# Squares of two norms kept apart, six of eight added in pairs before TensorE sums them

**Trace summary.** How to read it: one execution, slowest core, us unless ns; L and a number is a source line. 1 busy time by engine, 2 the same in 40 slices (tenths; PEclk the granted TensorE clock), 3 DMA queues, 4 the chain that set the end, 5 groups by cost and what they waited for, 6 DMA issues and landing times.

```text
span 941.7 us, 17930 instructions
## 1 busy us (share of the span) xinstructions
PE 918.1 (97%) x6249; PEld 834.5 (89%) x6249; DVE 710.9 (75%) x1382; ACT 547.4 (58%) x1091; POOL 67.7 (7%) x76
## 2 busy tenths in 40 slices
PE   6999999999999999989999999999899999999997
PEld 5999998888899999988888888889788888888886
DVE  4899767888866566698888887567987888888652
ACT  5694466665644456676665655446666665655442
POOL 1037310000000010000000000001600000000000
PEclk9999999999999999999999999999999999999999
DMA  9443535766666637502666665665520666666661
GB/s 235 122 119 113 157 113 145 206 189 179 182 197 185 196 93 222 147 1 85 185 197 186 194 192 174 184 190 151 155 70 2 177 190 193 189 190 186 185 185 46
DMA packets 275603, 148.50 MB, mean 158 GB/s; under 512 B 5993, under 2 KB 273242, under 8 KB 275546
## 3 DMA queue, kind: packets, MB, share of 16 engines
q1 hardware_dynamic: 274618, 146.02, 53.9%
q0 software_dynamic: 608, 1.52, 0.6%
q10 hardware_dynamic: 320, 0.20, 0.1%
HBM read 146.39 MB, written 1.06 MB: 157 GB/s over the span
## 4 chain that ended last, share of the span: by engine, by line
PE 70%; issue 20%; DVE 5%; ACT 3%; DMA 1%; POOL 0%; ACTq 0%; POOLq 0%; DVEq 0%
PE bank L515 25%; PE bank L514 11%; PE bank L498 9%; PE bank L499 9%; PE bank L500 9%; PE bank L505 1%; PE bank L517 1%; DVE wlo L1703 1%; PE bank L525 1%; PE bank L949 1%; DMA un<-in_pre_mix_norm 1%; PE bank L573 1%; DVE un L2216 0%; PE bank L614 0%; DVE x L2234 0%
## 5 line engine op out<-in xcount | busy, mean ns | idle before, releaser
L515 PE MATMUL bank<-x,whi 128*128 128x512 f32 x1177 | 404.5, 396 | 0.0
L514 PE MATMUL bank<-x,wlo 128*128 128x256 f32 x1036 | 290.4, 280 | 0.4 <-DVE x L2178 0.4
L1703 DVE TENSOR_TENSOR wlo<-raw,whi 128x1024 fp32r<-128x1024 f32 (+3 forms) x184 | 205.9, 1135 | 72.6 <-ACT whi L1242 72.6
L515 PEld LDWEIGHTS bank<-x,whi 128*128 128x128 f32 x1177 | 211.3, 188 | 39.7
L1242 ACT CAST whi<-raw 128x1024 fp32r<-128x1024 f32 (+3 forms) x184 | 175.2, 964 | 56.9 <-PE bank L500 34.2
L514 PEld LDWEIGHTS bank<-x,wlo 128*128 128x128 f32 x1036 | 195.4, 189 | 7.2 <-DVE x L2178 1.0
L1854 DVE TENSOR_TENSOR wlo<-raw,whi 128x1024 fp32r<-128x1024 f32 x108 | 131.9, 1221 | 24.0 <-ACT whi L1331 24.0
L498 PE MATMUL bank<-x,whi 128*128 128x256 f32 (+1 forms) x421 | 122.9, 292 | 3.0 <-DVE ar L2327 2.7
L499 PE MATMUL bank<-x,whi 128*128 128x256 f32 (+1 forms) x421 | 120.6, 286 | 0.0
L500 PE MATMUL bank<-x,wlo 128*128 128x256 f32 (+1 forms) x421 | 120.5, 286 | 0.0
L515 PE MATMUL bank<-ar,whi 128*128 128x512 f32 x330 | 115.5, 398 | 0.0
(11 more groups left out here) (234 smaller groups left out, 1470.8 us busy)
## 6 DMA issues: line engine op xcount, KB each, us to landing
raw<-in_ffn_w_gate SPq DMA_DIRECT2D x44, 512.0 KB, 4.6
raw<-in_ffn_w_up SPq DMA_DIRECT2D x44, 512.0 KB, 4.5
raw<-in_ffn_w_down SPq DMA_DIRECT2D x32, 448.0 KB, 4.2
raw<-in_w_gate SPq DMA_DIRECT2D x22, 512.0 KB, 4.8
raw<-in_w_up SPq DMA_DIRECT2D x22, 512.0 KB, 4.3
raw<-in_w_in SPq DMA_DIRECT2D x20, 512.0 KB, 3.8
raw<-in_even_w_in SPq DMA_DIRECT2D x18, 512.0 KB, 4.7
raw<-in_ffn_w_down SPq DMA_DIRECT2D x16, 512.0 KB, 4.5
```

The source lines that it names most:

```text
L514: pe.matmul(o[:, 0:T], w[1], x[:, 0], start=False, stop=False, skip_group_check=True)
L515: ins = pe.matmul(o[:, 0:2 * T], w[0], x, start=first, stop=last, skip_group_check=True)
L1703: ins = v.tensor_tensor(l_, x, h_.bitcast(F32), ALU.subtract)
```

**Old kernel.**

| what | before |
|---|---|
| median time of 3 runs | 942.74 us (941.89 to 944.16) |
| profiled execution: time, span | 943.7 us, 941.7 us |
| PE busy in the span | 918.1 us (97%) |
| DVE, ACT busy in the span | 710.9 us (75%), 547.4 us (58%) |
| granted TensorE clock, whole span | 0.999 |
| from 134.5 to 146.0 us (11.5 us, x0): PE, DVE, ACT busy | 11.14, 8.08, 7.07 us |
| matmul records of the square sums (L573) | 64, of 136.1 to 344.7 us |
| square of one tile on ACT (L1256, from `res`) | 399/402/420 ns |
| sum of two tiles on DVE (L1715) | 415/418/426 ns |

**Reference program.**

```python
def rms_norm(x, g):
    xf = x.astype(jnp.float32)
    y = xf * lax.rsqrt(jnp.mean(xf * xf, axis=-1, keepdims=True) + RMS_EPS)
    return (y * g.astype(jnp.float32)).astype(x.dtype)
...
        mix = mixer(rms_norm(h, pre_mix_norm[l]), w_in[l], conv_a_w[l], conv_b_w[l],
                    conv_b_bias[l], ln_b_gain[l], ln_b_bias[l], w_out[l])
        h = h + rms_norm(mix, post_mix_norm[l])
        ff = swiglu(rms_norm(h, pre_ffn_norm[l]), w_gate[l], w_up[l], w_down[l])
        h = h + rms_norm(ff, post_ffn_norm[l])
```

**Change tried.** The squares of x0 and x1 go to eight buffers of their own (`sqx`, 256 columns each, in a part of the scratch tile `un`), so ACT no longer waits for TensorE in between. DVE adds the squares of tiles 0 and 1, 2 and 3, 4 and 5 in place, each between the two additions of the stream's tiles 2 and 3, 4 and 5, 6 and 7. TensorE sums these three pairs, and the squares of tiles 6 and 7 singly: five tiles in place of eight.

```diff
+        sqx = [un[:, 3072 + T * j:3072 + T * (j + 1)] for j in range(KT)]
...
                 def add(k):
-                    pe.wait_ge(g("sq_done"), SQ0[name] + k + 1)
+                    if k < KT - 2 and k % 2 == 0:
+                        return
+                    if k < KT - 2:
+                        pe.wait_ge(g("pair_added"), 3 * PE_SUMMED.index(name) + k // 2 + 1)
+                    else:
+                        pe.wait_ge(g("sq_done"), SQ0[name] + k + 1)
+                    src = sqx[k if k >= KT - 2 else k - 1]
                     for b in range(NB):
-                        ins = pe.matmul(bank[6][:, b:b + 1], sq[:, k % 2, b * P:(b + 1) * P], onec[:, 0:1],
-                                        start=k == 0 and b == 0, stop=k == KT - 1, skip_group_check=True)
-                    ins.then_inc(g("stat_sum_done") if k == KT - 1 else g("sq_summed"), 1)
+                        ins = pe.matmul(bank[6][:, b:b + 1], src[:, b * P:(b + 1) * P], onec[:, 0:1],
+                                        start=k == 1 and b == 0, stop=k == KT - 1, skip_group_check=True)
+                    if k == KT - 1:
+                        ins.then_inc(g("stat_sum_done"), 1)
...
-                if m >= 2 and name in PE_SUMMED:
-                    act.wait_ge(g("sq_summed"), (KT - 1) * PE_SUMMED.index(name) + m - 1)
-                elif m >= 2:
+                if m >= 2 and name not in PE_SUMMED:
                     act.wait_ge(g("ssq_done"), SS0[name] + max(1, m - 2))
-                act.activation(sq[:, m % 2, :], src, ACT.Square).then_inc(g("sq_done"), 1)
+                act.activation(sqx[m] if name in PE_SUMMED else sq[:, m % 2, :], src, ACT.Square).then_inc(g("sq_done"), 1)
...
+                def squares(q):
+
+                    v.wait_ge(g("sq_done"), SQ0[f"x{ph}"] + 2 * q + 2)
+                    v.tensor_tensor(sqx[2 * q], sqx[2 * q], sqx[2 * q + 1], ALU.add).then_inc(g("pair_added"), 1)
+
                 for q in range(4):
                     added(2 * q)
                     if q == 0:
                         scaled_one(1)
+                    else:
+                        squares(q - 1)
                     added(2 * q + 1)
                     join(ph, 2 * q)
```

**Outcome.** Change in run time: -0.31%.

| what | before | after |
|---|---|---|
| median time, 20 runs each | 943.89 us (941.87 to 947.63) | 940.89 us (940.18 to 941.67) |
| ratio, 95% interval | 1 | 0.9969 (0.9960 to 0.9979) |
| profiled execution: time, span | 943.7 us, 941.7 us | 941.45 us, 939.5 us |
| PE, DVE, ACT busy in the span | 918.1, 710.9, 547.4 us | 915.4, 712.6, 546.8 us |
| records of the square sums | 64 | 40 |

The kernel became 0.31% faster, 3.0 us by the medians. That is more than the 1.8 us of the forecast sum, although the time itself came out as forecast. Two things make up the difference: work saved on TensorE, and a fall of TensorE's clock that some runs of the kernel before show and none of the kernel after.

What follows compares the result with a forecast made beforehand. The prediction took TensorE to bound the kernel behind both post-norms. Two counted groups of 0.45 us in each of two places save 1.8 us: 942.7 - 1.8 = 940.9 us, stated as 941.0, range 939.8 to 942.4 us.

Steps and rivals of the forecast that it cites:

- the forecast sum: Two counted groups in each of two places, 2 x 2 x 0.45 = 1.8 us, taken from 942.7 us.
- Which work sets the time: Behind both post-norms TensorE sets the pace, its longest wait on one line totalling 2.1 us; work saved shortens the end.
- The price of a sum: Large matmuls of one weight pair start 0.35 us apart, 0.80 us around a group of four: 0.45 us a group.
- The third, that of tile 0: Dropping tile 0's group buys nothing: TensorE still waits for the low part of tile 2, now 0.36 us, only longer.
- DVE's additions: Three in each place, 0.42 us each, where DVE idles 0.24 us for ACT; operands about 0.05 us later to each pair.
- split the fourth weight tile sooner: ACT no longer waits for the sums, so it splits this tile sooner; nothing behind should take the gain back.
- The way to the other side: DVE becomes the limit, operands 0.42 us later to each of three pairs: 943.5 us; chance of slower 0.06.
- the step "942.7 less 1.8": Whole kernel: 942.7 us before, less 1.8 us of saved groups, gives 940.9 us, stated as 941.0.
- the likeliest case: Whole kernel within 0.2% of the time before, chance 0.52; faster by over 0.2% had 0.42.

**Why the prediction was right, and where it was not.**

**Which work sets the time: right.** I took TensorE to set the pace behind both post-norms, so that work taken from it there comes off the end. From the first matmul behind the first post-norm to the one behind the second, the time fell from 196.96 to 196.07 us, and from there to the second layer's attention from 74.07 to 73.18 us. The 1.78 us saved by there are not given back later.

**The price of a sum: right.** I priced one tile's sum of squares at 0.45 us of TensorE and counted two of the three dropped ones in each place, 1.8 us in all. The two places gave 0.89 us each. The third, that of tile 0, was called worthless since TensorE then only waits longer for the low part of tile 2. With tile 0 summed singly again, the kernel took 940.78 us, beside 941.17 us for the change on the same chip, and the two waits together shrank from 1.6 to 0.7 us.

**DVE's additions: right.** They were to fall into DVE's wait for ACT and to bring the operands about 0.05 us later to each pair. With the additions left out (and with them three squares of each mean), the kernel took 941.32 us, no less than the 941.17 us with them. DVE took 2.40 us for a pair of tiles, 1.2 us a tile as forecast, and the low part of tile 2 came no later: 2.81 us behind the first matmul, before 2.80 us. The freed ACT began to split the fourth weight tile sooner, as forecast (8.5 in place of 10.3 us behind the same matmul), which alone earned nothing.

**The way to the other side, DVE as the limit, did not come about;** TensorE waits for the operand of tile 2 in each of the two norms (0.81 and 0.79 us) and for none behind it.

**What the sum lacked.** The time was forecast as 941.0 us and came out as 940.89 us, inside the range. But the step "942.7 less 1.8" took the before-time as one number, and the likeliest case was set at "within 0.2%". The measured ratio is 0.9969 (0.9960 to 0.9979), faster by over 0.2%. The missing term is a fall of TensorE's granted clock. In 28 of 58 runs of the kernel before the mean clock was 0.994 or less, which I take as a fall, and these runs took 945.2 us on average; the 30 without took 942.6 us, and all 58 943.85 us. So the falls cost the kernel before 1.25 us on average. In 32 runs of the change there was none, and the mean was 941.0 us. Of the 2.9 us between the means, 1.6 us is thus there without any fall (the traces make it 1.8 us) and 1.25 us is the falls. The forecast landed on the time because its starting value, 942.74 us, was a median of three runs close to the level without a fall; 20 runs gave 943.89 us, and 943.89 less 1.8 would have been 942.1 us, 1.2 us more than measured. That the two came out so close is luck; the saving of 1.8 us is not.

**The main cause, stated outright.** TensorE has four fewer sums of squares to do where it never waits: 4 x 0.45 = 1.8 us, measured 1.78 us. By that the second layer's attention stage comes earlier, and the clock fall stays away. Runs of the kernel before with a lowered mean clock, about half of them, took 2.6 us more than the others; in a traced run with eight separate places and all eight tiles still summed, whose clock fell to half in that stage, the stage took 2.9 us more. This second part is shown by placing filler: seven matmuls of filler behind each of the two norms, which put the attention stage back by 1.3 us, brought the fall back in 8 of 12 runs (944.23 us); fourteen of the same behind the attention stage did in none of 12 (942.45 us). The eight separate places for the squares, with all eight tiles still summed, gave 943.45 us with 4 of 12 runs fallen: freeing ACT is worth nothing by itself.

**What stays open.** Why the clock falls in one run and not in the next of the same kernel isn't settled. The profiled run of the kernel before reached the end of the stage's longest wait at 405.95 us and kept its clock; a run with the filler reached it at 404.47 us and lost it. So the time since the start alone does not decide. The traces hold a better measure: the moment near 20 us at which the clock first comes up. The profile's record of the clock begins only there, but the spacing of TensorE's matmuls of 272 columns shows it. The kernel before:

```profile
20.57 0.43 PE L498 MATMUL bank<-x,whi 128*128 128x272 f32 x1
20.80 0.35 PE L499 MATMUL bank<-x,whi 128*128 128x272 f32 x1
20.99 0.29 PE L500 MATMUL bank<-x,wlo 128*128 128x272 f32 x1
21.11 0.29 PE L498 MATMUL bank<-x,whi 128*128 128x272 f32 x1
```

The kernel with the additions left out:

```profile
17.08 0.43 PE L501 MATMUL bank<-x,wlo 128*128 128x272 f32 x1
17.31 0.37 PE L499 MATMUL bank<-x,whi 128*128 128x272 f32 x1
17.51 0.28 PE L500 MATMUL bank<-x,whi 128*128 128x272 f32 x1
17.63 0.29 PE L501 MATMUL bank<-x,wlo 128*128 128x272 f32 x1
```

The matmuls start 0.23 us apart until 20.93 us in the one and until 17.48 us in the other, and 0.12 to 0.13 us apart from there. Counted from that moment, the longest wait ended after 385.24 and 385.47 us in the two traced runs whose clock fell, and the fall came after 385.7 us in both. It ended after 385.02 us in the profiled run of the kernel before and after 383.3 to 384.9 us in the five other traced runs whose clock held. So in all eight traces the clock fell where the wait ended late by this measure. No run tests it on purpose, and a fallen run of the kernel before was not traced.

The same moment goes with a second difference. Runs without a fall differ among each other by 1.2 to 2.0 us, in all kernels. In the traces part of it lies ahead of the change: from the first large matmul, near 14.6 us, to the one behind the first post-norm it took 119.9 us in the profiled runs of before and after, where the clock came up 5.9 us behind that matmul, and 118.6 us in those with the additions left out and with tile 0 summed singly, where it came up after 3.0 us; the four other runs lie between, in the same order.

**What to carry to other kernels.**

Price an instruction on the busiest engine by where it stands: the same 0.45 us counted in full where TensorE never waited and for nothing ahead of a wait that the next operand ends. Work moved to another engine is free if it falls between an instruction of that engine and one that waits for a third engine anyway. And where single runs of a kernel lie in clusters, put each run's mean clock beside its time before pricing a change: in this kernel 1.3 us more or less ahead of a stage with short waits on TensorE decided how often the clock held there.

**What the runs showed of the hardware.**

In two traced runs the granted clock fell from 1.00 to 0.50 in a stage where TensorE stood still for at most 0.91 us at a time. It fell 0.46 and 0.24 us behind the end of that wait and came back 10.2 us later, although TensorE was busy all that time. In the run with eight separate places and all eight tiles summed TensorE had been busy 3.60 of the 4 us from 400 us on and 1.09 of the 2 us up to the fall at 406 us. The kernel before, busy for the same 3.60 and 1.09 us there, kept its clock in the profiled run. That the clock has just these two levels agrees with the Trainium skill, "TensorE: Matmul & The Clock Gate", section "Part 1: The HAM clock gate (the "warmup" mystery)". The same section says that the count by which the chip judges TensorE's activity is free-running and does not start with the kernel. This would fit that the same kernel falls in one run and not in the next, and that a shift of 1.3 us changes how often; no run here shows the count itself.

Ten microseconds at half clock cost 2.9 us (48.97 against 46.1 us), not five: one round of the stage's matmuls took 4.33 in place of 2.42 us, 1.8 times as long and not twice, and 0.95 us of TensorE's waits were filled by the slower work.
